# Weight chunks stored as four blocks of 2 KB per partition, and gathered by each transfer

### What is the reference?

```python
h = rms_norm(x, g_mix)
u, vg, q, k, v, ga, gb = in_projection(h, w_in, ln_v_g, ln_v_b)      # z = h @ w_in
q = rotary(q, pos)
k = rotary(k, pos)
y_a = spatial_gate(u, vg, w_s, b_s)
...
    y_b = swa_prompt(q, k, v, sinks)          # or swa_sample with the cached window
...
merged = jax.nn.sigmoid(ga) * (y_a @ w_pa) + jax.nn.sigmoid(gb) * (y_b @ w_pb)
x = x + merged @ w_o
y_f, new_conv = conv_ffn(rms_norm(x, g_ffn), prefix, w_up, conv_w, conv_b, w_down)
x = x + y_f
```

### What was edited?

In DRAM a chunk was one row of 8 KB for each partition, one behind the other. It becomes four blocks of 256 KB, and each block has 2 KB for each partition. The transfer reads the four parts of a partition from the four blocks into the same 8 KB of `W` as before. The first chunk (`w_first`) and all other inputs stay as they are. The place of every weight in SBUF, the order of issues and the waits are the same. The array is laid out on the host ahead of the launch.

```diff
+PIECES = 4
...
-            sp.dma_start(W[:, c % NW, :], w_all[c - 1]).then_inc(w_in[c % NW], 16)
+            sp.dma_start(W[:, c % NW, :].rearrange("p (q n) -> p q n", q=PIECES),
+                         w_all[c - 1].rearrange("q p n -> p q n")).then_inc(w_in[c % NW], 16)
...
-        "w_first": w_all[0].reshape(P, 2, CH // 2).transpose(1, 0, 2), "w_all": w_all[1:], "cols": cols,
+        "w_first": w_all[0].reshape(P, 2, CH // 2).transpose(1, 0, 2), "w_all": w_all[1:].reshape(CHUNKS - 1, P, PIECES, CH // PIECES).transpose(0, 2, 1, 3), "cols": cols,
```

### What does the profiler show before the change?

One profiled execution on the slowest core, in us unless ns is written; L12 is line 12 of the kernel. 1 busy time (PEld: TensorE's weight loads), 2 busy tenths in 40 slices (PEclk: granted clock), 3 DMA queues, 4 the chain that ended last, 5 costly groups with the idle time before them and its releaser, 6 DMA issues.

```text
span 225.6 us, 6280 instructions; the slowest of 8 cores (221.8 to 225.6 us)
## 1 busy us (share of the span) xinstructions
PE 210.6 (93%) x2672; PEld 202.7 (90%) x2672; DVE 187.3 (83%) x359; ACT 155.4 (69%) x249; POOL 30.2 (13%) x56
## 2 busy tenths in 40 slices
PE   6779999999999999999999999998999996999970
PEld 6779998999688999999999999998999996999960
DVE  2436899899998987894989989999979899899754
ACT  3301687999796447523498989799977995888530
POOL 1000200012000000000022132525445112000000
PEclk9699999999999999999999999999999999999997
DMA  6999999999999999999999999999999999992002
GB/s 114 281 309 326 349 320 344 330 325 334 314 324 336 363 295 309 320 349 299 327 315 291 338 315 328 349 321 349 321 338 338 325 337 317 341 330 96 0 3 95
DMA packets 11021, 66.07 MB, mean 293 GB/s; under 512 B 1365, under 2 KB 2158, under 8 KB 3568
## 3 DMA queue, kind: packets, MB, share of 16 engines
q1 hardware_dynamic: 10848, 65.65, 89.2%
q10 hardware_dynamic: 144, 0.01, 0.0%
HBM read 64.44 MB, written 1.21 MB: 291 GB/s over the span
## 4 chain that ended last, share of the span: by engine, by line
PE 49%; DMA 22%; DVE 17%; issue 4%; SPq 3%; ACT 3%; DVEq 0%
PE PS L809 20%; DMA W<-in_every 15%; PE PS L814 8%; PE PS L816 8%; PE PS L815 8%; DVE Wl L509 7%; DMA Xp<-in_every 7%; DVE cc L753 3%; ACT Wh L319 2%; PE PS L921 2%; PE PS L878 1%; DVE Gl L764 1%; DVE ssum L564 1%; PE PS L907 1%; DVE H L560 1%
## 5 line engine op out<-in xcount | busy, mean ns | idle before, releaser
L509 DVE SCALAR_TENSOR_TENSOR Wl<-W,Wh 128x2048 f16<-128x2048 f32 x40 | 91.0, 2283 | 4.9 <-ACT Wh L319 4.9
L319 ACT ACTIVATE Wh<-W 128x2048 f16<-128x2048 f32 x40 | 75.6, 1903 | 15.5 <-DMA W<-in_every 15.4
L809 PE MATMUL PS<-H,W 128*128 128x131 f32 (+1 forms) x608 | 73.4, 280 | 3.4 <-DMA W<-in_every 3.4
L809 PEld LDWEIGHTS PS<-H,W 128*128 128x128 f32 x608 | 71.2, 193 | 3.9 <-DMA W<-in_every 3.7
L814 PE MATMUL PS<-Hh,Wh 128*128 128x131 f16 x336 | 59.8, 222 | 0.9 <-DVE Wl L509 0.7
L816 PE MATMUL PS<-Hh,Wl 128*128 128x131 f16 x336 | 59.8, 221 | 0.0
L815 PE MATMUL PS<-Hl,Wh 128*128 128x131 f16 x336 | 59.8, 220 | 0.0
L814 PE MATMUL PS<-Gh,Wh 128*128 128x131 f16 x192 | 34.0, 223 | 1.8 <-DVE Gl L764 1.8
L814 PEld LDWEIGHTS PS<-Hh,Wh 128*128 128x128 f16 x336 | 32.6, 97 | 2.6 <-issue 2.3
L815 PE MATMUL PS<-Gl,Wh 128*128 128x131 f16 x192 | 33.9, 220 | 0.0
L816 PE MATMUL PS<-Gh,Wl 128*128 128x131 f16 x192 | 33.9, 221 | 0.0
(11 more groups left out here) (198 smaller groups left out, 282.5 us busy)
## 6 DMA issues: line engine op xcount, KB each, us to landing
W<-in_every SPq DMA_DIRECT2D x58, 1024.0 KB, 14.1
W<-in_every SPq DMA_DIRECT2D x2, 512.0 KB, 7.1
gmsb<-in_every SPq DMA_DIRECT2D x1, 774.0 KB, 19.7
X<-in_every SPq DMA_DIRECT2D x2, 262.0 KB, 5.1
out_y<-X SPq DMA_DIRECT2D x2, 262.0 KB
Xp<-in_every SPq DMA_DIRECT2D x1, 512.0 KB, 15.2
attsb<-in_every SPq DMA_DIRECT2D x1, 264.5 KB, 18.3
ropesb<-in_every SPq DMA_DIRECT2D x1, 259.0 KB, 15.1
```

The costliest lines, as they stand in the source:

```text
L319: A(Wh[:, s % NH, :], W[:, c % NW, :], ACT.Copy, scale=W_UP).then_inc(hi_done, 1)
L509: STT(Wl[:, s % NH, :], W[:, SPLIT[s] % NW, :], W_UP, Wh[:, s % NH, :], ALU.mult, ALU.subtract)\
L809: return MM(out, W[:, c % NW, blk(i)], x, start=first, stop=last)
```

### What were the times without the change?

| what | before |
|---|---|
| time, median of 3 runs | 226.48 us (225.85 to 226.78) |
| the profiled execution's own time | 227.32 us |
| its span, slowest core | 225.6 us (cores 221.8 to 225.6) |
| PE busy | 210.6 us, 93% |
| DVE busy | 187.3 us, 83% |
| ACT busy | 155.4 us, 69% |
| DMA queue of SyncE | 10,848 packets, 65.65 MB, 89.2% of 16 engines' span |
| HBM read | 64.44 MB |
| chain that ended last | PE 49%, DMA 22%, DVE 17% |

### Faster or slower?

Slower: a run takes 5.6% more time than it did.

| | before | after |
|---|---|---|
| time, median | 226.63 us (225.85 to 227.46, 4 runs) | 239.25 us (238.68 to 241.31, 4 runs) |
| ratio after / before | | 1.056, 95% interval 1.052 to 1.060 |
| profiled execution: its time, span | 227.32 us, 225.6 us | 239.12 us, 237.4 us |

The kernel is slower by 12.6 us. Each run here is a different placement on a chip, and the chips differ, so every experiment is compared with the kernel before that ran beside it. In some executions the cores of one die, or of both, showed a lower granted clock; where that bears on a number, it is said with the number.

A forecast was written before the change was run, and what follows sets the result against it. The prediction took the kernel to be bound by its weight stream, closely followed by TensorE. It added 0.6 us for short rows and nothing for issues to 226.5 us, about 227.0 us, range 223 to 234 us.

The forecast's parts named there:

- What bounds the kernel: Where the change acts, the weight stream bounds the kernel, DMA engines 0.99 to 1.00 busy, closely followed by TensorE.
- No byte and no instruction more, three pieces more for each row: Each 8 KB weight row becomes four of 2 KB: 29,696 pieces instead of 7,424, no byte or instruction added.
- The price of short rows: In the weight stream, 2 KB rows cost nothing to a few per cent; estimate 0.3% of about 200 us, 0.6 us.
- would go through almost whole: A weight-stream rate lower by 4% would lengthen the kernel almost fully, to 234 us; slower by over 0.5%: chance 0.35.
- should add nothing: At the issues of the chunks, 0.33 us each, most with slack, four times the pieces add no time.
- The strongest way to the other side: Engines reading 16 KB instead of 64 KB apart: 3% more rate, 223 us; faster by over 0.5%: chance 0.24.

### Why was the prediction wrong?

The forecast was 227.0 us, with a range of 223 to 234; the kernel took 239.25 us, 5.6% more than before.

**What bounds the kernel: right.** The forecast put the weight stream first, with engines 0.99 to 1.00 busy, and TensorE close behind. With a third of the float16 matmuls left out, which took TensorE's busy time to 183.1 us (on the first chip with all of them 210.6), the kernel before went from 224.94 to only 223.81 us.

**No byte and no instruction more, three pieces more for each row: right.** The bytes stayed at 66.07 MB, and the packets went from 11,021 to 33,293.

**The price of short rows, 0.3% of the stream or 0.6 us: this step failed.** It rested on the GB/s of two stretches of 2 us, 335 and 302, in which rows of about 2 KB arrive. They do, but they are 17% of the bytes in the first and 27% in the second, and such a stretch swings far more than the effect: the slower kernel has 366 and 346 GB/s in the same two. From this the forecast drew a price between nothing and a few per cent, and put it at 0.3% without a reason. The trace of the kernel before had the answer in its packet records. An undelayed packet of 8 KB took 309 ns, one of 4 KB 159 and one of 2 KB 84 (85 for the rows of 2,072 B in the first of those stretches), so each carries about 9 ns besides its bytes. Four of 84 ns are 336, 27 ns more for each of 7,424 rows. Over 16 engines that is 12.5 us, and 12.6 us were measured. That these agree to 0.1 us is in part luck: over the eight cores the engines were busy a mean of 10.6 us longer, and the rest came from elsewhere.

The main cause of the measured outcome, 12.6 us more, is this fixed time of about 9 ns for each of 22,272 more pieces. With the rows cut into 2 KB, but the pieces left one behind the other in DRAM, the kernel took 235.7 and 236.0 us at a clock near 1.00, beside 224.94 before. The whole change on the same chip took 235.9, 237.5 and once 240.9. With the pieces alone the DMA engines were 1.00 to 1.02 busy in every long stretch from 24 to 203 us, so they waited for nothing and carried the same bytes in more time. With less matmul work in both kernels, pieces instead of whole rows cost 11.9 us, and the engines were busy 14.8 us longer for the same bytes. The Trainium skill's "DMA: Bandwidth & Descriptors", section "Why small descriptors are slow (HBM only)", names a fixed overhead for each packet inside the engine. The trace agrees on there being one, and has about 9 ns for it.

**That a lower rate "would go through almost whole": right.** The forecast gave 234 us for 4% less rate; the long stretches lost 6 to 7% and the time grew by 5.6%. Where the stream has slack it doesn't go through. On a chip that granted TensorE 0.90 of its clock from 24 us on and 0.81 from 104, where it had almost no gap, the kernel before took 247.44 us and the one with the pieces one behind the other 248.06.

**That four times the pieces "should add nothing" to the issues: wrong, though not the main cost.** They went from a median of 0.33 to 1.14 us. Holding the chunks in flight to five, with whole rows, changed the time by a ratio of 1.001 (0.998 to 1.004), so that a shorter lead by itself costs nothing, and with the pieces alone the engines stayed full. With rows cut into eight pieces it did show: issues had a median of 2.3 us, and the DMA engines of the slowest core were only 0.55 busy from 84 to 92 us, after SyncE had given out no chunk since 77 us, busy with issuing outputs.

**The strongest way to the other side, engines that read 16 KB instead of 64 KB apart reading better, so that the kernel gets faster: not seen.** With whole rows taken in turn from four blocks 256 KB apart, a packet took a mean of 393 ns, before 396, and the time was 246.88 us beside 247.44, on the chip with less clock, where the engines had room. Small effects of either sign are not excluded: gathered pieces had a mean of 103 and 105 ns in two runs, pieces one behind the other 106 in three.

What stays open is how much of the fixed time is hidden in the delays of a packet. The means rose by 17 and 24 ns for 8 KB in two runs of the whole change and by 27 to 28 with the pieces one behind the other, the medians by 27. Of the 11.8 us between the two profiled spans 9.1 are busy engine time. The other 2.7 were not followed up: the engines' share dips to 0.97 and 0.98 in the long stretches, and TensorE was granted 0.98 from 24 to 104 us and 0.87 from 190 to 203, where before it had 1.00.

### What carries over to other kernels?

Where a DMA stream is busy to the end and sets the time, count its pieces: further pieces times the fixed time of one, over 16 engines, is about the time added to the kernel. Take that fixed time from packet durations by size in the trace at hand, from two or three sizes that the kernel already moves, not from GB/s of short stretches. Then ask whether TensorE has a gap at all, because on a chip that granted less clock the same longer packets cost 0.6 us of 248. When the pieces get many, look also at how long SyncE issues, and whether the engines run dry meanwhile.

### What did the runs show of the hardware?

- An undelayed packet of this stream took 46 ns for 1 KB, 84 for 2 KB, 159 for 4 KB and 309 for 8 KB: 22.3, 24.4, 25.8 and 26.5 GB/s for one engine. The specifications in the Trainium skill's "DMA: Bandwidth & Descriptors" put the line rate at 512 B and more. The measurement decides here: 2 KB is 8% under 8 KB, and that came through to the time.
- The delay on top did not hide it, although the mean packet of 8 KB took 396 ns with all eight cores reading. One would think that a delay of 87 ns absorbs 27 ns of the engine's own. It absorbed a part at most: 17 and 24 of the 27 appeared in the means of the change's two runs, and all of it with the pieces one behind the other.
- SyncE's issue of a chunk of 1 MB took a median of 0.33 us with 128 pieces (0.54 with the rows from four blocks), 0.38 with 256, 0.63 to 1.14 with 512 and 2.28 with 1,024.
- The same kernel took 224.3 to 226.6 us on chips that granted its cores a mean clock of 0.97 to 1.00, and 247.4 on one that granted 0.85 to 0.89. TensorE was the bound there: with the whole rows from four blocks it was busy 96% of the span, and 91% of the chain that ended last was its work.
